# Four of the eight pooling band groups of each quarter issued behind the last sine sums

**Profile.** The page is one execution under the profiler, slowest core; times in us unless marked ns, Lnnn a source line. Parts: engine busy times, 40 slices in busy tenths (PEclk is TensorE's granted clock), DMA queues, the critical chain, the costliest instruction groups (busy, mean ns, idle before and its releaser), DMA issues.

```text
span 972.2 us, 15704 instructions; the slowest of 8 cores (969.1 to 972.2 us)
## 1 busy us (share of the span) xinstructions
PE 930.0 (96%) x5588; PEld 538.2 (55%) x5628; DVE 670.8 (69%) x819; ACT 430.0 (44%) x649; POOL 68.9 (7%) x107
## 2 busy tenths in 40 slices
PE   4599999999999999999999999998999999999997
PEld 1455787544687644478754468773444444444443
DVE  3888699979689988969997969999111121111477
ACT  5887535338633536753533873352211112111243
POOL 1000000000000000000000000000000002333200
PEclk9799999999999999999999999999999999999999
DMA  8773220763411286221076421129962225031197
GB/s 267 165 155 61 66 66 2 199 148 97 72 46 43 81 201 148 43 66 52 16 181 156 107 50 44 44 65 227 225 199 44 44 46 128 1 52 36 53 293 262
DMA packets 34624, 103.28 MB, mean 106 GB/s; under 512 B 3246, under 2 KB 6062, under 8 KB 32499
## 3 DMA queue, kind: packets, MB, share of 16 engines
q1 hardware_dynamic: 21651, 78.67, 26.5%
q0 software_dynamic: 12896, 23.60, 16.3%
HBM read 109.06 MB, written 15.73 MB: 128 GB/s over the span
## 4 chain that ended last, share of the span: by engine, by line
PE 86%; DVE 5%; issue 4%; ACT 3%; DMA 1%; DVEq 0%; SPq 0%; ACTq 0%
PE ps L506 84%; PE ps L596 1%; DMA s_PW<-zT 1%; DVE s_AR L1341 1%; ACT s_AR L903 1%; PE ps L733 1%; DVE s_HT L1296 0%; PE ps L739 0%; DVE s_AR L1486 0%; ACT s_AR L1027 0%; PE ps L518 0%; PE ps L637 0%; PE ps L532 0%; ACT s_AR L970 0%; DVE s_AR L1477 0%
## 5 line engine op out<-in xcount | busy, mean ns | idle before, releaser
L506 PE MATMUL ps<-s_AR 128*128 128x256 bf16 (+1 forms) x2286 | 347.3, 308 | 4.7 <-DVE s_AR L1486 2.7
L506 PEld LDWEIGHTS ps<-s_AR 128*128 128x128 bf16 x2304 | 225.1, 98 | 115.9 <-issue 7.2
L506 PE MATMUL ps<-s_HT,s_AR 128*128 128x512 bf16 (+1 forms) x1056 | 233.9, 374 | 1.5 <-DVE s_AR L1535 1.1
L506 PE MATMUL ps<-s_HT,s_PW 128*128 128x512 bf16 x768 | 170.3, 379 | 0.0
L506 PEld LDWEIGHTS ps<-s_HT,s_AR 128*128 128x128 bf16 x1056 | 103.6, 98 | 119.9 <-issue 2.2
L506 PEld LDWEIGHTS ps<-s_HT,s_PW 128*128 128x128 bf16 x768 | 75.1, 98 | 85.3
L1341 DVE SCALAR_TENSOR_TENSOR s_AR<-s_AR,s_par 128x1536 f32<-128x1536 f32 x80 | 99.1, 1280 | 4.2 <-ACT s_AR L1004 2.1
L1543 DVE TENSOR_TENSOR s_AR<-ps,s_AR 128x512 bf16<-128x512 f32 x32 | 22.1, 692 | 89.6 <-PE ps L506 89.6
L1550 DVE TENSOR_TENSOR s_AR<-ps,s_AR 128x512 f32<-128x512 f32 x32 | 22.1, 692 | 88.4 <-PE ps L506 88.4
L1193 ACT ACTIVATE s_AR<-ps,s_par 128x512 f32<-128x512 f32 x32 | 22.0, 687 | 88.6 <-DVE s_AR L1550 78.3
L506 PE MATMUL ps<-s_PW,s_AR 128*128 128x512 bf16 x246 | 58.8, 379 | 0.5
(11 more groups left out here) (127 smaller groups left out, 1000.0 us busy)
## 6 DMA issues: line engine op xcount, KB each, us to landing
s_AR<-ftab SPq DMA_DIRECT2D x32, 512.0 KB, 3.8
s_AR<-itab SPq DMA_DIRECT2D x16, 1024.0 KB, 9.3
s_AR<-x_tiles SPq DMA_DIRECT2D x16, 512.0 KB, 13.5
s_PW<-x SPq DMA_DIRECT2D x16, 512.0 KB, 7.0
out<-s_PW SPq DMA_DIRECT2D x15, 512.0 KB, 5.5
s_PW<-w_in POOLq DMA_DIRECT2D x12, 512.0 KB, 9.7
s_AR<-w_in POOLq DMA_DIRECT2D x8, 512.0 KB, 11.1
yhs<-s_AR SPq DMA_DIRECT2D x4, 1024.0 KB, 6.6
```

The source lines that it names most:

```text
L506: last = e.matmul(out, lhsT=l, rhs=r, start=(start and i == 0), stop=(stop and i == len(pairs) - 1))
```

**Timings so far.**

| what | before |
|---|---|
| runs, median (lowest) | 974.57 us (973.17) |
| profiled execution, and its span | 973.75 us, 972.2 us |
| TensorE (PE) busy | 930.0 us, 96% |
| VectorE (DVE) busy | 670.8 us, 69% |
| ScalarE (ACT) busy | 430.0 us, 44% |
| chain that ended last | PE 86%, DVE 5%, issue 4%, ACT 3% |
| first quarter: last cosine butterfly (DVE L1424) | starts 163.74 us, takes 0.68 us |
| granted TensorE clock, slowest to fastest core | 0.986 to 0.997 |

**Computes.**

```python
h = rms_norm(x, g_norm[l])
proj = h @ w_in[l] + b_in[l]          # x0, x1, v, hy_z, pl_in, pl_z, gates
uc = centred_short_conv(hy_in, conv_w[l], conv_b[l])
x0, x1, v = uc[..., :Dh], uc[..., Dh:2 * Dh], uc[..., 2 * Dh:]
v = bidir_long_conv(v * x1, k_fwd, k_bwd, hyena_d[l])   # FFT product, 2 * SEQ points
y_h = v * x0 * jax.nn.silu(hy_z)
out_h = y_h @ w_hyena_out[l]
# mean over windows of 2, 4, 8, 16 rows minus the row, then a 256x256 matmul per group
y_p = multiscale_pool_mixer(pl_in, pool_w[l], pool_b[l], pool_scale[l]) * jax.nn.silu(pl_z)
out_p = y_p @ w_pool_out[l]
merged = gates[..., 0, :] * out_h + gates[..., 1, :] * out_p
x = x + merged @ w_out[l]
return rms_norm(x, g_final)
```

**Modification.** In the order of TensorE and in that of ScalarE, the eight band groups of a quarter, which stood between the last cosine sums and the last sine sums, are split: groups 0 to 3 stay, groups 4 to 7 go behind the sine sums and their copies. Nothing else is changed, and no wait is added or removed.

```diff
@@ pe_program
                 cosines(q, 3)
-                pool_band(q, range(8))
+                pool_band(q, range(4))
                 sines(q, 3)
+                pool_band(q, range(4, 8))
                 z_proj(q, 1, range(4))
                 pool_out(q, range(8))
@@ act_program
                 copy_c(q, 3)
-                pool_band_copy(q, range(8))
+                pool_band_copy(q, range(4))
                 copy_s(q, 3)
+                pool_band_copy(q, range(4, 8))
                 for r in range(4):
                     silu(q, 1, r)
                 pool_gate(q, range(8))
```

**Predicted.** The prediction took TensorE, busy almost without a gap in fixed order, as the bound. Three quarters' 0.9 us plus about 0.15 us in the last gave +1.1 us on 974.6, so 975.6; it stated 975.5 us, range 973.0 to 977.6.

**Effect.** The edit hardly moved the run time (+0.27%).

| what | before | with the change |
|---|---|---|
| runs, median (range) | 974.57 us (973.17 and up) | 977.31 us (976.11 to 978.17) |
| ratio, 95% interval | | 1.0027 [1.0015, 1.0039] |
| profiled execution, its slowest core | 972.2 us | 975.4 us |
| core 0, first to last instruction | 972.2 us | 974.8 us |
| TensorE busy, slowest core | 930.0 us | 930.0 us |

The kernel became slower by 0.27%, about 2.7 us (1.5 to 3.8 by the interval). In some executions the cores of one die show a lower granted clock and take far longer (one of the 7 runs of before took 1100.58 us); the ratios here, and the medians given with the experiments, are of the fast runs alone.

What follows compares the result with a forecast made beforehand.

Steps and rivals of the forecast that it cites:

- Direction and mechanism: Sine-sum stretch of each quarter: band groups 4 to 7 speed up, but ScalarE's second sine copy delays their bank; +1.1 us.
- TensorE's new wait: Before the projection behind band groups 4 to 7: TensorE waits 1.2 us for bank 5, free at about 173.4.
- The saving: Band groups 4 to 7 behind the sine sums run at 0.45 us instead of 0.67 us apart: about 0.9 us saved.
- The cost: Second sine copy waits for VectorE's butterflies, then band copy 4: projection starts 0.3 us later; three quarters, 0.9 us.
- The last quarter's term: Inverse waits 2.7 us for VectorE; a 0.3 us later gate costs its first pool product about 0.15 us.
- The strongest way to the other side: Sine-sum copy not held up, TensorE doesn't wait: 0.8 us kept per quarter, 3 us in all, 971.5 us.

**Why the prediction was right in its mechanism and too small in its size.**

The main cause: on ScalarE, which works strictly in order, band copies 4 to 7 stood behind the second copy of the last sine sums, and that copy waited for VectorE's butterflies of the step before. TensorE then waited 1.5 to 1.6 us per quarter for the first of these band copies. It was shown by moving things one at a time: the new order on ScalarE alone took 985.05 us, the new order on TensorE alone 972.42 us, and the whole change with only the band copies put ahead of the second sine copy 971.76 us, where the kernel before took 974.69 us beside them. The whole change took 977.31 us against 974.57 us, ratio 1.0027 [1.0015, 1.0039].

- **Direction and mechanism were right.** It was forecast that the band groups run faster behind the sine sums, that the second sine copy would wait for VectorE, and that the wait for the bank would outweigh the gain. TensorE's new wait is in the trace, four times (1.46 to 1.59 us, forecast 1.2), and it has no other new one up to the inverse. That the time still fell inside the range was luck in part: the measured loss is over twice the forecast one.
- **The saving was slightly small.** Forecast 0.9 us per quarter, because band groups 4 to 7 need not wait for copies 0 to 3. With TensorE's order alone, the projection came 1.08 us earlier (8.85 instead of 9.93 us behind the first band load), and the quarter was 1.1 us shorter. In the whole change this term has no effect of its own, as TensorE waits for the bank either way.
- **The cost was mis-sized, and this is the step that failed.** The forecast laid the chain end to end: butterflies end, copy 1.02 us, band copy 0.68 us, TensorE starts the projection that needs the bank, 1.70 us in all and 0.3 us later than before. Measured in the first quarter: the butterflies ended at 171.56, the copy started at 171.66, the band copy at 172.58, it took 0.77 us and ended at 173.35, and TensorE started at 173.49. That is 1.93 us in all and 0.53 us later than before. Three things make up the difference of 0.23 us. The two handoffs were left out (0.10 us from VectorE to ScalarE, 0.14 us from ScalarE to TensorE). The 0.68 us of a band copy was the pace of eight that overlap, where one takes 0.77 us. And the band copy starts 0.10 us before the copy in front of it ends, which gives a little back. In the later quarters it was 0.58 to 0.65 us, because the butterflies end another 0.12 us later against the band groups than in the first quarter, the only one that was read for the forecast. The Trainium skill says in "Perfetto Trace Analysis", section "Per-instruction lifecycle: what the profiler-reported window actually captures", that the spreading of a semaphore's update lies outside the reported window of an instruction. The gaps of 0.10 and 0.14 us in this trace agree with it.
- **The last quarter's term failed too.** Forecast 0.15 us out of 0.3, because VectorE's first pool product started 0.17 us behind the end of its gate (the activation on ScalarE that it reads), which was read as slack. It was the handoff: in the last quarter the gate ended at 658.53 and the product started at 658.70 before; with the change it was 660.72 and 660.89, again 0.17 us, and now with a wait of 0.62 us shown in front of it. So the gate already held the product, if only by 0.07 us: with TensorE's order alone the gate ended 1.08 us earlier and the product started 0.07 us earlier. A later gate therefore costs in full, and the last quarter paid the whole 0.64 us. With ScalarE's order alone the same product waited 2.13 us.
- **The sum.** Forecast 3 x 0.3 + 0.15 = about 1.1 us; by the trace of core 0 3 x 0.58 + 0.64 = 2.4 us at the release of the last inverse, and 2.7 us in the medians; where the other 0.3 us arises was not traced. The terms of the forecast add up to 975.6 us, and 975.5 was stated. The range (973.0 to 977.6) held the median of 977.31 only just.
- **The strongest way to the other side** was 3 us gained if the second sine copy did not hold up the band copies. The kernel that removed only that hold-up had a ratio of 0.9973 [0.9961, 0.9986], which is 2.6 us. Its terms were not the forecast ones: 3 us counted 0.8 us in all four quarters, and the trace has 1.1 us in three of them and 0.1 us in the last, where VectorE was hardly earlier. That is 3.4 us, of which not all reached the medians.

What stays open: that the copy would have cost less had VectorE been earlier. The trace names VectorE's butterflies as what ended ScalarE's wait in all four quarters, but no kernel with earlier butterflies was tried. Open too is why the granted clock falls in the inverse on some cores and not on others.

**What to carry to other kernels.**

When work is moved on one engine, its followers on another engine need an order of their own: ask which instruction they stand behind there, and what that one waits for. Here the same move on TensorE was worth a gain of 0.2% with the copies left where they were, and a loss of 0.3% with the copies moved along. And when a forecast is a sum of a chain, take each handoff from a row where the next engine visibly waited, and the length of one instruction from its own row, not from the pace of a group; a start right behind a release by the usual handoff can be a wait, and not slack.

**What the runs showed that was not expected.**

The handoffs repeat closely: 0.10 us from VectorE's end to ScalarE's start, 0.17 us from ScalarE's end to VectorE's start, and 0.14 us from ScalarE's end to TensorE's start. The last was 0.143 to 0.146 us in all four quarters of all 8 cores, with the whole change and with ScalarE's order alone. A wait is not shown as idle time when the engine was still finishing its instruction before: the pool product of the last quarter had no bracket before the change, started 0.17 us behind its gate's end, and moved one for one with the gate when that came 0.64 us later (the whole change) and 2.15 us later (ScalarE's order alone).

TensorE's waits of 1.5 us did not cost any clock: the stretch from 163 to 640 us, with the first three of them, has a granted clock of 1.00 (2.4 GHz) before and with the change, and so has core 0 from 640 to 668 us, where the fourth lies. On all 8 cores a quarter took between 159.06 and 159.20 us. With ScalarE's order alone, where the waits are 1.99 us, 4 of 8 cores lost 1.7 us in one quarter each. On three of these the quarter took 162.39 us instead of 160.71; on one the granted clock was 0.91 from 163 to 182 us, against 1.00 on a core that lost nothing. The columns are the stretch and its length, busy us and instructions of PE, PEld, DVE, ACT and POOL, then clock, DMA share and GB/s; before, and then with the change:

```profile
163.00:640.00 477.00, 473.90 (x3133) 298.65 (x3147) 415.31 (x480) 244.67 (x358) 15.58 (x38) 1.00 0.38 91
```

```profile
163.00:640.00 477.00, 471.66 (x3130) 296.57 (x3129) 413.53 (x478) 243.90 (x357) 15.60 (x38) 1.00 0.38 91
```
